# Projection steps dealt out one by one, DRAM scratch laid out by partition, the first conv tap on ScalarE, and even room for sparse-attention steps

**Trace summary.** One profiled execution on the slowest core, in us unless ns is written; L12 is line 12 of the kernel. 1 busy time (PEld: TensorE's weight loads), 2 busy tenths in 40 slices (PEclk: granted clock), 3 DMA queues, 4 the chain that ended last, 5 costly groups with the idle time before them and its releaser, 6 DMA issues.

```text
span 3275.1 us, 56497 instructions; the slowest of 8 cores (3229.3 to 3275.1 us)
## 1 busy us (share of the span) xinstructions
PE 2916.4 (89%) x17888; PEld 1376.7 (42%) x17888; DVE 1616.6 (49%) x3310; ACT 1263.9 (39%) x2273; POOL 533.1 (16%) x1026
## 2 busy tenths in 40 slices
PE   5998999999799888889878899878889889998998
PEld 2443444444344344444434444434444444444443
DVE  2335733483377474344565542666333554445434
ACT  2014611253144556434545530344334554445201
POOL 2001100001022323221210200132322321012000
PEclk9999999998799999999989998999999999999999
DMA  9586765563866454444365330784212623144211
GB/s 196 140 187 173 202 172 100 172 178 107 137 142 151 145 159 124 103 102 102 109 129 172 70 114 24 195 214 133 69 68 69 183 68 73 63 85 164 72 65 74
DMA packets 177415, 409.53 MB, mean 125 GB/s; under 512 B 19272, under 2 KB 101704, under 8 KB 169864
## 3 DMA queue, kind: packets, MB, share of 16 engines
q1 hardware_dynamic: 167416, 357.93, 38.8%
q0 software_dynamic: 9712, 47.99, 9.1%
HBM read 359.95 MB, written 117.49 MB: 146 GB/s over the span
## 4 chain that ended last, share of the span: by engine, by line
PE 70%; DVE 8%; DMA 7%; issue 6%; ACT 5%; SPq 3%; POOL 1%; DVEq 0%; ACTq 0%; POOLq 0%
PE dense L770 33%; PE dense L781 17%; PE aa L967 3%; PE dense L804 3%; ACT pt L1118 3%; PE pp L940 3%; PE dense L831 2%; PE dense L839 2%; DMA w<-w13b 2%; PE pp L862 2%; DVE cacc L1207 2%; PE xp L794 1%; PE pp L943 1%; DVE nh L1179 1%; DMA fm<-stage 1%
## 5 line engine op out<-in xcount | busy, mean ns | idle before, releaser
L770 PE MATMUL dense<-hT,w 128*128 128x512 bf16 x5632 | 1315.9, 386 | 34.0 <-DMA w<-w13b 17.5
L770 PEld LDWEIGHTS dense<-hT,w 128*128 128x128 bf16 x5632 | 531.6, 99 | 664.4 <-issue 107.8
L1118 ACT ACTIVATE pt<-pp 128x1024 bf16<-128x1024 f32 (+4 forms) x576 | 477.6, 829 | 517.4 <-PE pp L940 278.8
L997 ACT ACTIVATE tt<-dense 128x512 f32<-128x512 f32 x352 | 210.2, 597 | 821.7 <-PE dense L770 821.5
L1133 DVE SCALAR_TENSOR_TENSOR tt<-tt,dense 128x512 f32<-128x512 f32 x352 | 240.7, 684 | 408.6 <-ACT tt L997 408.5
L1164 DVE SCALAR_TENSOR_TENSOR xs<-dense,xs 128x512 f32<-128x512 f32 x256 | 176.6, 690 | 365.6 <-PE dense L781 365.3
L1154 DVE TENSOR_TENSOR aT<-tt,dense 128x512 bf16<-128x512 f32 x352 | 242.0, 688 | 179.7 <-PE dense L770 167.8
L781 PE MATMUL dense<-w2a,aT 128*128 128x512 bf16 x1024 | 267.7, 384 | 0.0
L781 PE MATMUL dense<-w2b,aT 128*128 128x512 bf16 x1024 | 266.2, 383 | 0.0
L804 PE MATMUL dense<-hT,w 128*128 128x512 bf16 x1024 | 243.1, 390 | 13.8 <-ACT row_a L1036 5.6
L1369 DVE TENSOR_TENSOR pt<-pt,mask 128x1024 bf16<-128x1024 bf16 x224 | 143.3, 640 | 198.8 <-ACT pt L1118 196.5
(11 more groups left out here) (167 smaller groups left out, 2725.4 us busy)
## 6 DMA issues: line engine op xcount, KB each, us to landing
w<-w13b SPq DMA_DIRECT2D x154, 512.0 KB, 4.1
xs<-x SPq DMA_DIRECT2D x32, 512.0 KB, 5.8
w2b<-w2b SPq DMA_DIRECT2D x16, 1024.0 KB, 10.7
xm<-xs SPq DMA_DIRECT2D x32, 512.0 KB, 2.8
fm<-stage SPq DMA_DIRECT2D x128, 128.0 KB, 3.3
xs<-xm SPq DMA_DIRECT2D x32, 512.0 KB, 5.4
out<-xs SPq DMA_DIRECT2D x32, 512.0 KB, 4.7
w2a<-w2b SPq DMA_DIRECT2D x14, 1024.0 KB, 7.2
```

What stands on the lines that cost most here:

```text
L770: ins = e.matmul(d[:, :], lhsT=w13[sl][:, 0 if k == "u" else 1, q, :], rhs=hT[:, q, h * 512:(h + 1) * 512], start=(q == 0), stop=(q == 7))
L997: e.activation(out=t[:], in_=dense[bank[st]][:, :], func=AF.Tanh, scale=0.5).then_inc(*act.inc("tanhed", st))
L1118: e.activation(out=pt[n % 3][0:r, :, c0:c1], in_=pp[0:r, :, c0:c1], func=AF.Exp, scale=SC_N).then_inc(*act.inc("exped", st))
```

**Timings so far.**

- median of 3 runs: 3285.81 us (3278.42 to 3286.2)
- the profiled execution: 3276.7 us
- its span on the slowest core: 3275.1 us
- TensorE busy: 2916.4 us (89%)
- VectorE / ScalarE / GpSimd busy: 1616.6 / 1263.9 / 533.1 us
- DMA moved: 409.53 MB, mean 125 GB/s
- granted TensorE clock, mean: 0.966 on the slowest core

**Task.**

```python
x = x + 0.5 * swiglu(rmsnorm(x, ffn1_norm), w1, w3, w2)         # D=1024, DFF=2816
h = rmsnorm(x, mix_norm)
p = h @ w_in                     # q k v o | gates | NSA q, 6 x kv, gates
qk = silu(causal_conv([mq, mk], conv_w))                        # 4 taps
y_mlstm = mlstm_chunkwise(mq, mk, mv, ...)                      # 4 heads x 128
y_nsa = g0 * compressed + g1 * selected_blocks + g2 * window    # 8 heads x 64, 2 kv groups
x = x + concat(y_mlstm, y_nsa) @ w_out
x = x + 0.5 * swiglu(rmsnorm(x, ffn2_norm), w1, w3, w2)
out = rmsnorm(x, final_norm)                                    # 16 x 2048 x 1024
```

**Change tried.** Five things, in one diff: (1) the first 12 feature-major steps stay alone, 16 token-major steps are put singly among the other 20, and 8 (before 12) follow at the end, with the next block's eight norms among them; (2) `vml`, `sig`, `vv` and `selb` are laid out in DRAM so that a read takes long runs per partition; (3) in the conv, the first tap and the copy of the tile are both ScalarE's, the 3-column halo and tail copies are GpSimd's, and ScalarE waits for the slot's former tile to be staged before it writes either; (4) the cost of a sparse item depends less on its width (1 to 4 chunks of 128 queries): the two steps of an item together from 0.3 + 0.4 x width to 1.2 + 0.1 x width; (5) the down weights' first load is split and comes later, and the DRAM casts are placed at other steps (14/8/18 to 11/0/29 over three blocks).

```diff
@@ proj_steps
-        if n % 4 == 3 and 2 <= n // 4 < 6:
-            for _ in range(3):
-                step(tokens.pop(0))
-    for n in range(12):
+        if n >= 12 and n % 5:
+            step(tokens.pop(0))
+    for n in range(8):
         step(tokens.pop(0))
         if after is not None:
-            out += [("nx", 1) + after + (i,) for i in range(8) if 3 * i // 2 + 1 == n]
-            out += [("nm", 1) + after + (i,) for i in range(8) if 3 * i // 2 == n]
-            out += [("nt", 1) + after + (i,) for i in range(6) if 3 * i // 2 + 3 == n]
-    return out + waiting
+            out += [("nx", 1) + after + (n - 1,)] if n else []
+            out.append(("nm", 1) + after + (n,))
+            out += [("nt", 1) + after + (n - 2,)] if n >= 2 else []
+    return out + waiting + ([("nx", 1) + after + (7,)] if after is not None else [])
@@ mixer_steps
-            out.append((("nv", s, n - 2), 0.1 + 0.2 * (hi - lo + 1)))
+            out.append((("nv", s, n - 2), 0.6 + 0.05 * (hi - lo + 1)))
...
-            out.append((("ns", s, n), 0.2 + 0.2 * (hi - lo + 1) + room))
+            out.append((("ns", s, n), 0.6 + 0.05 * (hi - lo + 1) + room))
@@ build_program
-    vml_d = scratch("vml", [nseq, T, 4, 130])
-    sig_d = scratch("sig", [nseq, T, 512])
-    vv_d = scratch("vv", [nseq, T, 4, 66])
+    vml_d = scratch("vml", [nseq, 128, 16, 4, 130])
+    sig_d = scratch("sig", [nseq, 128, 16, 512])
+    vv_d = scratch("vv", [nseq, 128, 16, 4, 66])
...
-    selb_d = scratch("selb", [nseq, 2, 32, T])
+    selb_d = scratch("selb", [nseq, 2, 4, 2, 16 * 512])
...
-        pool_at.setdefault(pos["nm", 1, 0, 0, 7], []).append(("const",))
-        pool_at.setdefault(pos[w13_units[2][0]], []).append(("w2", 0))
+        for q in range(3):
+            pool_at.setdefault(pos[w13_units[4 + q][0]], []).append(("w2", 0, q))
+        pool_at.setdefault(pos[w13_units[8][0]], []).append(("const",))
...
-        turns = [vs[44 * n // 14] for n in range(14)] + [vs[44 + 2 * n] for n in range(8)] + [vs[88 + 44 * n // 18] for n in range(18)]
+        turns = [vs[4 * n] for n in range(11)] + [vs[88 + 44 * n // 29] for n in range(29)]
@@ scalar_program, pf
                         if cslot_free[st] is not None:
-                            act.wait_ge("convolved", cslot_free[st])
-                        e.copy(out=qpre[cslot[st]][:, 3:515], in_=d[:, :]).then_inc(*act.inc("evacuated", st))
+                            old = cslot_free[st]
+                            act.wait_ge("convolved", old)
+                            if tail_kept(old):
+                                act.wait_ge("halo", (("pf",) + old[1:], 1))
+                            act.wait_ge("conv_staged", old)
+                        if n_in_block(st) < 2:
+                            act.wait_ge("summed", ("y", 0, s, b, 1, 7, 1))
+                        act.wait_ge("const_sp", 0)
+                        e.copy(out=qpre[cslot[st]][:, 3:515], in_=d[:, :])
+                        e.activation(out=cacc[cslot[st]][:], in_=d[:, :], func=AF.Copy, scale=convw[:, CONV[t], 3:4]).then_inc(*act.inc("evacuated", st))
@@ vector_program, pf
+                    dve.wait_ge("halo", (st, 0))
                     dve.wait_ge("evacuated", st)
-                    if (b, h) == (0, 0):
-                        e.memset(q[:, 0:3], 0.0).then_inc(*dve.inc("conv_step", (st, "halo")))
-                    else:
-                        dve.wait_ge("conv_step", (("pf", s, b - (h == 0), t, 1 - h), "tail"))
-                        e.tensor_copy(out=q[:, 0:3], in_=tails[:, c, :]).then_inc(*dve.inc("conv_step", (st, "halo")))
-                    if (b, h) != (1, 1):
-                        dve.wait_ge("conv_step", (st, "halo"))
-                        e.tensor_copy(out=tails[:, c, :], in_=q[:, 512:515]).then_inc(*dve.inc("conv_step", (st, "tail")))
-                    if cslot_free[st] is not None:
-                        dve.wait_ge("conv_staged", cslot_free[st])
...
-                    e.tensor_scalar(out=a[:], in0=q[:, 3:515], scalar1=convw[:, c, 3:4], scalar2=None, op0=ALU.mult
-                                    ).then_inc(*dve.inc("conv_step", (st, 3)))
...
                     for r in (2, 1, 0):
...
                         ins = e.scalar_tensor_tensor(out=a[:], in0=q[:, r:r + 512], scalar=convw[:, c, r:r + 1], in1=a[:], op0=ALU.mult, op1=ALU.add)
@@ gpsimd_program
+                elif k == "pf":
...
+                        if (b, h) == (0, 0):
+                            e.memset(q[:, 0:3], 0.0).then_inc(*pool.inc("halo", (st, 0)))
+                        else:
+                            pool.wait_ge("halo", (("pf", s, b - (h == 0), t, 1 - h), 1))
+                            e.tensor_copy(out=q[:, 0:3], in_=tails[:, c, :]).then_inc(*pool.inc("halo", (st, 0)))
+                        if tail_kept(st):
+                            pool.wait_ge("halo", (st, 0))
+                            pool.wait_ge("evacuated", st)
+                            e.tensor_copy(out=tails[:, c, :], in_=q[:, 512:515]).then_inc(*pool.inc("halo", (st, 1)))
@@ sync_program, selb, mask, mvload
-                        e.dma_start(out=vml_d[s, r0:r0 + 128], in_=vst[i % 2][:]).then_inc(*sp.inc(f"v_out{i % 2}", (s, b, i), 16))
+                        e.dma_start(out=vml_d[s, :, 8 * b + i], in_=vst[i % 2][:]).then_inc(*sp.inc(f"v_out{i % 2}", (s, b, i), 16))
...
-                    e.dma_start(out=selb_d[s, g, :, i * 512:(i + 1) * 512], in_=selT[0:32, :]).then_inc(*sp.inc("selb_out", op[1], 16))
+                    for a in range(2):
+                        e.dma_start(out=selb_d[s, g, i, a].rearrange("(j c) -> j c", j=16), in_=selT[a:32:2, :]
+                                    ).then_inc(*sp.inc("selb_out", op[1] if a else (op[1], 0), 16))
...
-            sp.e.dma_start(out=mv[sl][:].rearrange("p c h d -> p c (h d)"), in_=vml_d[s, r0:r0 + 512].rearrange("(c p) h d -> p c (h d)", p=128)
+            sp.e.dma_start(out=mv[sl][:].rearrange("p c h d -> p (c h d)"), in_=vml_d[s, :, 4 * i:4 * i + 4].rearrange("p c h d -> p (c h d)")
                            ).then_inc(*sp.inc(f"mv_in{sl}", (s, i), 16))
```

More of the change, by code:

```diff
@@ L717, in build_program @@
         for kv in range(2):
-            later(pos[turns[4 * kv + 7]] + 2, "cw1", kv)
+            later(pos[turns[4 * kv + 6]] + 2, "cw1", kv)
         lp = [st for st in plan if st[0] == "pf"][-1]
@@ L1019, in scalar_program @@
                     if t in CONV:
+                        _, s, b, t, h = st
                         if cslot_free[st] is not None:
-                            act.wait_ge("convolved", cslot_free[st])
-                        e.copy(out=qpre[cslot[st]][:, 3:515], in_=d[:, :]).then_inc(*act.inc("evacuated", st))
+                            old = cslot_free[st]
[8 more added lines that the diff above has]
+                        e.activation(out=cacc[cslot[st]][:], in_=d[:, :], func=AF.Copy, scale=convw[:, CONV[t], 3:4]).then_inc(*act.inc("evacuated", st))
                     else:
@@ L1186, in vector_program @@
                     q, a = qpre[cslot[st]], cacc[cslot[st]]
+                    dve.wait_ge("halo", (st, 0))
                     dve.wait_ge("evacuated", st)
-                    if (b, h) == (0, 0):
-                        e.memset(q[:, 0:3], 0.0).then_inc(*dve.inc("conv_step", (st, "halo")))
-                    else:
-                        dve.wait_ge("conv_step", (("pf", s, b - (h == 0), t, 1 - h), "tail"))
-                        e.tensor_copy(out=q[:, 0:3], in_=tails[:, c, :]).then_inc(*dve.inc("conv_step", (st, "halo")))
-                    if (b, h) != (1, 1):
-                        dve.wait_ge("conv_step", (st, "halo"))
-                        e.tensor_copy(out=tails[:, c, :], in_=q[:, 512:515]).then_inc(*dve.inc("conv_step", (st, "tail")))
-                    if cslot_free[st] is not None:
-                        dve.wait_ge("conv_staged", cslot_free[st])
[L1198 to L1201, removed]
-                    e.tensor_scalar(out=a[:], in0=q[:, 3:515], scalar1=convw[:, c, 3:4], scalar2=None, op0=ALU.mult
-                                    ).then_inc(*dve.inc("conv_step", (st, 3)))
-                    dve.wait_ge("conv_step", (st, "halo"))
                     for r in (2, 1, 0):
-                        dve.wait_ge("conv_step", (st, r + 1))
+                        if r < 2:
+                            dve.wait_ge("conv_step", (st, r + 1))
                         ins = e.scalar_tensor_tensor(out=a[:], in0=q[:, r:r + 512], scalar=convw[:, c, r:r + 1], in1=a[:], op0=ALU.mult, op1=ALU.add)
@@ L1222, in vector_program @@
                         e.tensor_scalar(out=gnh[:], in0=gnh[:], scalar1=0.5, scalar2=None, op0=ALU.mult).then_inc(*dve.inc("const_dve", 1))
[L1223 to L1227, removed]
                 elif k == "pr1":
@@ L1454, in load @@
                     unit = w2_units[n][0]
-                    for q in range(3):
+                    for q in what[2:] or range(3):
```

(55 more changed lines are left out.)

**Outcome.** New time over old: 0.9834, so faster.

The changed kernel takes 3227.74 us (median of 4 runs, 3226.74 to 3229.31) against 3282.2 us before: a ratio of 0.9834, 95% interval 0.9817 to 0.9851, about 54 us less. The profiled executions differ by 48.7 us of span (3275.1 to 3226.4).

What follows compares the result with a forecast made beforehand. TensorE, busy 89% of the span, was taken as the bound, so only closing its idle gaps gains. Terms -6 -8 -10 -6 +12 +6 +5 gave about -7 us: 3278 us, range 3242 to 3312.

Steps and rivals of the forecast that it cites:

- contention term: Second block's weights: fewer casts beside them, and longer mask pieces, gain 10 us.
- their 8 us: Mixer's start: the 21 us load shares engines with loads in pieces four times as long; gain 4 us for each of two sequences.
- Early weights: Wait for a first weight early on, 24 us on the chain, shortened by spreading the down weights over three later places: 6 us.
- The conv loop: First six pairs of a block: evacuation waits for staging, up to 1 us lost each, some 12 us over four blocks.
- Token steps: Later pairs of a block's projections: single token steps there give back about 6 us.
- block ends: Eight norms share 8 tokens instead of 12 at the block's end; three block ends lose about 2 us each.
- Even sparse steps: Wide score tiles get less room, narrow ones more; more wide ones meet and TensorE waits: 5 us lost.

Runs made afterwards that it cites:

- DMA side: Kernel before with only the memory side: layouts by partition, split and later down weights, casts at other steps; 3226.78 and 3232.65 us.
- engine side: Kernel before with only single token steps, first tap and halo copies moved, even sparse costs; ratio 1.0026 (0.9974 to 1.0077).

**Why the prediction was wrong.**

Forecast was 3278 us, about no change, in a range from 3242 to 3312; measured were 3227.74 us, ratio 0.9834, against 3282.2 before. The forecast put 24 us of gain on the DMA side, and that side alone gave twice as much, by one of its parts; it charged 23 us of losses and 6 of gain to the engines, of which next to nothing was left in the whole.

**The main cause.** The gain comes from when weights are loaded and cast. With that alone changed (the first down weights split over three later places, the DRAM-to-DRAM casts moved to 11 in block 2 of sequence 0, none in the next block and 29 in the one after, and the loads that go with them) the kernel took 3235.95 us, a ratio of 0.9855 of the 0.9834 of the whole; in the mean of the eight cores its span was 3210.8 us, beside 3253.7 before and 3208.7 for the whole. Three waits of TensorE went: 11.5 us for a cast weight tile in the first FFN fell to 1.0; 8.7 us for weight tiles in the next FFN to none (that stage from 208.1 to 197.1 us, as some of the lost time was also a lower granted clock, 0.91 in the 40 us where the weights were late, and 1.00 in the same stretch without the wait); and 18.2 us for the mixer's first keys to 4.9, where the old plan had put eight casts of 512 KB into the very block in which the mixer starts. The three stages shrank by 12.0, 11.0 and 15.2 us on the slowest core, 38 of the 40.6 us by which these two profiles differ.

**The step that failed is the contention term: its size, and what it was put down to.** I had put 10 us on "fewer casts beside the second block's weights and longer mask pieces" and credited the 21 us load at the mixer's start to the layouts (8 us for two sequences). The block from which the casts vanish altogether was in the diff (14/8/18 to 11/0/29), and I priced only the 14 to 11. With the layouts alone the mixer's wait stayed (16.9 us) and the kernel took 3286.05 us against 3283.82: their 8 us, and the mask's part of the 10, did not show. With the casts moved and the old layouts the wait fell to 4.9 us. The loads were slow for what ran beside them, not for their pieces. The Trainium skill, in "DMA: Bandwidth & Descriptors", section "Issuing engines are not separate DMA queues", says that DMAs of ScalarE, SyncE or GpSimd all run on the same 16 engines and interleave; the trace agrees: around the mixer's start the 128 KB loads of keys on SyncE's queue took 16.2 us to land in the kernel before, with four casts of GpSimd's queue beside them, and 8.8 us in the kernel that moved them away and kept the layouts; 512 KB weight tiles took 14.0 and 11.3 us. Of the casts, the split and the loads that moved with them, none was tried by itself.

**Early weights, 6 us forecast.** Right in kind and too small: that stage got 12.0 us shorter where only the weights' timing changed, 8.9 us in the full change. The forecast read the load's 24 us off the chain; the wait for it was 11.5 us.

**The conv loop, 12 us lost.** The loop exists: ScalarE's copies waited 16.9 us for staging and VectorE's taps 30.4 us for ScalarE in the first block's projections, and TensorE itself waited 8.8 us for the tap. But it cost next to nothing in sum, since other waits came in its place when it was taken away: with the conv as before, TensorE waited 8.8 us there for the copy of a tile without conv. Putting the conv back changed the projections of the first two blocks by +0.5 and -0.5 us on the slowest core, and the whole was 3233.79 to 3240.19 us, not faster. The forecast had halved its loss "where other waits don't cover it"; they covered nearly all of it.

**Token steps, 6 us back, and block ends, 6 us lost.** Neither came as forecast. The second block's projections are 6.4 us longer, with either form of the conv, but not at the block's end, where eight norms now share fewer token steps: in the last 63 us of the stage TensorE is idle 4.8 us, before and after. The loss lies in the steps ahead of it, 4.2 us of it at a granted clock of 0.94 instead of 1.00 and 1.8 us idle. That its size is the 6 us charged to three block ends together is chance. In the first block, where the copy of one tile had held TensorE for 7.1 us because of a late store, the stage moved by only 0.9 us.

**Even sparse steps, 5 us lost.** The wait for the exponential grew as forecast, from 48.4 us in 63 places to 59.0 in 70, and is 50.7 in 64 with the old costs put back in the changed kernel. The total did not follow: with the old costs it took 3229.94 and 3231.66 us, the same within what these runs resolve. What the new costs lose in one stage comes back in others: in the median of the eight cores the FFN that runs beside compression and mLSTM is 289.4 us with them and 279.3 without, and all later stages are 1944.2 and 1952.6 us. The engine side as a whole is within 1.0026 (0.9974 to 1.0077) of the kernel before; alone, its later stages are 12.7 us shorter and its earlier ones about as much longer.

**What stays open.** Whether the second FFN's 11 us come from the casts or from the compression weights' load, which moved with them, was not separated, nor how much of the first FFN's comes from the split. The row of later stages, the largest of all with 23.6 us, was not taken apart: the weights' timing alone has 6.2 us of it and the engine side alone 12.7. Nor were the 8 us between the weights' timing alone and the whole change assigned; in the mean of the eight cores they are 2.

**What to carry to other kernels.**

When a load is late on the chain, list everything that any queue issued in that stretch before asking about the load's own shape: here the timing of background casts and loads decided, in a kernel whose DMA engines were less than half busy on average, and the block that took eleven more casts did not make the later stages longer (1971.3 us beside 1977.5). A rearrangement of background transfers must be priced at the fullest stretch that it empties, not by how many transfers it moves in all. The length of a DMA on the chain is no price: 24 us there were 11.5 us of waiting. And a new wait of the bottleneck is not a loss until one has looked at which wait it replaces: here one of 8.8 us stood where another of 8.8 us would have been.

**What the runs showed of the hardware that was not expected.**

Larger pieces halved one load and not another: the mask (256 KB, pieces four times as long) landed in 6.5 us instead of 12.3, while the mLSTM values (520 KB, pieces four times as long too) took 14.7 instead of 14.8; why is not shown. And waits cost clock as well: in the 40 us in which the second block's weights were late TensorE was granted 0.91 of its full 2.4 GHz on average, against 1.00 in the same stretch of the kernel with the casts moved, where it was busy for all but 0.2 us. In the changed kernel's second projections a wait of 3.75 us for the tap ended at 643.46 us; the next 24 matmuls took 8.20 us, where 24 of the same line took 5.34 us soon after, and from 645 to 660 us the granted clock was 0.86.
